# A decoder layer on eight cores: block 7 scored before block 5's attention, four z_a units stored raw, and threshold search in four-step trees

## Chip, cores and metric

The kernel runs on the 8 cores of one Trainium2 chip. Each core has TensorE (PE), VectorE (DVE), ScalarE (ACT), GpSimd (POOL) and SyncE (SP), the last of which only issues transfers here. The metric is device microseconds of the slowest core; lower is better. No data passes between cores.

## The reference, cut to what matters

```python
h = rmsnorm(x, norm_g) @ w_in     # q, k, v, q_idx, w_idx, k_idx, z_a, u, v_b, z_b, g_a, g_b
# mixer A, per block of 128 queries (2 prompts of 4096 positions, 8 heads of 128, 2 kv heads)
s = einsum('bthd,bsd->bths', q_idx, k_idx) * (128 ** -0.5)      # 16 index heads
score = einsum('bths,bth->bts', relu(s), w_idx)
score = where(s_pos <= q_pos, score, -inf)
idx = top_k(score, 256)
o_a = softmax(q . k[idx]) @ v[idx]
# mixer B: gelu, layernorm, a 128 x 128 spatial product per chunk
y_a = (o_a * silu(z_a)) @ w_proj_a
y_b = (o_b * silu(z_b)) @ w_proj_b
out = x + (sigmoid(g_a) * y_a + sigmoid(g_b) * y_b) @ w_out     # then a final rmsnorm
```

One sample row per core with a paged cache goes through the same layer.

## The kernel before

A core owns 8 blocks of 128 positions (`OWN` = 8), block i with up to 512(i + 1) keys to look at. The program of each engine is written out by hand; engines meet only in semaphores (`x.at(event)` is the count to wait for), and each engine runs its instructions in order. The stages are: projection of keys, the query projections, the attention stage (about 430 to 1050 us), the spatial mixer, the two branch products, the output product.

In the attention stage every block i goes through four steps.

1. **Scoring**, `idx_block(i)`: 8(i + 1) pairs of (512 keys, 2 of 16 position groups). For a pair PE makes two products of 512 columns (L925), ACT takes their relu over 1024 columns (L1334), and after every second pair PE sums over the heads into bank 4 (L944). ACT copies finished groups of 512 keys into `accs[i % 2]` (L1385); the last group is taken over by DVE (L1796) in `setup(i)`.
2. **Search**: DVE looks for the score that 256 keys reach, by halving an interval 16 times. `iterate(i, k)` computes the two possible next thresholds (L1814), counts the scores at or above the threshold (L1815, over 512(i + 1) columns), and picks one (L1818).
3. **Mask**, `mask(i)` (L1827): one pass writes `negm`. There is one `negm`, so it waits until attention i - 1 is through.
4. **Attention** i: for each of 8(i + 1) tiles PE makes a score product (L1059), adds the mask by a product (L1060), ACT takes exp (L1352), PE multiplies by the values (L1078). The second half (g = 1) uses bank 4 for its sums, so it waits for the next block's L1796. `normalise(i, g)` on DVE divides by the sum, `att_out(i, g)` on PE transposes (L1086), `out_copy(i, g)` on DVE stores.

PE's order is: score 0, then for each i: score i + 1, wait for mask i, attention i. For i of 3 to 6 (`ahead(i)`) the first two score products of attention i stand within the end of the scoring before it. DVE's order is: finish search i, mask i, setup i + 1, `before_norm[i]` = (a, b) steps of search i + 1 ahead of the two normalisations, out copies, the rest of search i + 1 (that is during scoring i + 2).

Scoring leaves PE time free, which is filled with 24 **filler units** of an independent projection, 48 products of 352, 352 and 321 columns each (three thirds): 16 for the gate g_a, stored as tanh in f32 (`spill_g`), and 8 for z_a, stored as silu in bf16 (`spill_z`). `units` = [0, 1, 2, 1, 2, 2, 3, 3] says how many are spread over the scoring of each block (`fill_step`, L979); two come early, behind scoring 1, and the 8 for z_a make the tail, between attention 6 and attention 7 (`fill_unit`, L885). ACT evicts each third (L1361, `third_out`) or, in the tail, applies silu (`tail_out`, L1376). POOL loads the weights, three buffers deep. After mask 7 SP reads all of z_a back in one transfer; DVE multiplies attention's output with it (L1922).

Behind attention 7 come the sample row of the spatial mixer (ACT L1427, DVE down to L1933) and products of v_b on PE (L1136); PE waits for L1933 ahead of eight small transposes (L1168).

Of the kernel before, what the change touches and what calls it, by code (L numbers as in the profile page):

```python
# [24 lines left out]
NIT = 16  # L25
UNIT = 2.0 ** -40
# [36 lines left out]
def emit(nc, table):  # L63
# [34 lines left out]
    spill_g = nc.dram_tensor("spill_g", [16, 128, TOK + 1], F32).ap()  # L98
# [43 lines left out]
    halving = small(o, 8 * NIT, F32).rearrange("p (k s) -> p k s", s=2); o += 8 * NIT  # L142
# [158 lines left out]
    zaT = buf(120.5, 16 * KB)  # L301
    uz = [buf(136.5 + i * 2, 2 * KB) for i in range(4)]
# [75 lines left out]
    in_za = sig("in_za", 16)  # L378
    in_ga = [sig("in_ga%d" % i, 16) for i in range(2)]
# [48 lines left out]
    def ahead(i):  # L428

        return 3 <= i < OWN - 1  # L430
# [9 lines left out]
    last_pair = {i: 8 * gnum[(min(i + 1, OWN - 1), min(i + 1, OWN - 1))] + 7 for i in range(OWN)}  # L440
    first_group_after = {i: gnum[(i + 2, 0)] for i in range(OWN - 2)}
# [3 lines left out]
    units = [0, 1, 2, 1, 2, 2, 3, 3]  # L445
# [3 lines left out]
    tail_unit = EARLY + sum(units)  # L449
# [28 lines left out]
    before_norm = [(1, 2), (1, 1), (1, 2), (2, 2), (2, 3), (2, 3), (3, 3)]  # L478
# [10 lines left out]
    def sp_program(sp):  # L489
# [25 lines left out]
        for f in range(16):  # L515
# [3 lines left out]
        for f in range(16, 24):  # L519
# [6 lines left out]
        sp.dma_start(out=zaT3, in_=spill_z.rearrange("f p t -> p f t")).then_inc(in_za.sem, in_za.up(0))  # L526
# [10 lines left out]
        for t in range(3):  # L537
            sp.wait_ge(out_sp[t].sem, out_sp[t].at(15))
# [18 lines left out]
    def pool_program(pool):  # L557
# [162 lines left out]
    def pe_program(pe):  # L720
# [207 lines left out]
        def idx_sum(i, kg, j):  # L928
# [33 lines left out]

        def fill_step(i, s):
# [20 lines left out]
        def idx_block(i):  # L984
# [4 lines left out]
            for m, (kg, j) in enumerate(pairs):  # L989
# [5 lines left out]
                if m == 2 and i >= 2:  # L995
                    att_out(i - 2, 1)
# [5 lines left out]
                if j % 2 == 1 and last:  # L1002
                    if ahead(i - 1):

                        pe.wait_ge(mask_dve.sem, mask_dve.at(i - 1))
                        pe.wait_ge(idx_act.sem, idx_act.at(last_pair[i - 1] - 1))
                        for tile in attn_tiles(i - 1)[:2]:
# [38 lines left out]
        def att_scores(i, g, kb):  # L1046
# [16 lines left out]
        def att_pv(i, g, kb):  # L1063
# [28 lines left out]
        for i in range(OWN):  # L1092
            if i + 1 < OWN:
# [147 lines left out]
    def act_program(act):  # L1241
# [113 lines left out]
        def third_out(f, t):  # L1355
# [813 lines left out]
```

## Time and profile before

| | |
|---|---|
| median of 3 runs | 1578.15 us (1577.56 to 1581.15) |
| the profiled execution | 1576.06 us, span of its slowest core (core 5) 1574.8 |
| spans of the 8 cores | 1568.5 to 1574.8 us, mean granted clock 0.986 to 0.990 |
| PE, DVE, ACT, POOL busy | 1487.8, 848.1, 747.1, 158.2 us |

All engine times below are of core 5, in us from the start of its span. A matmul's recorded length is its latency, so back to back matmuls overlap and PE busy counts only stretches without any; start to start is what a product costs.

### The profile page before, as it was taken

To read this page: it belongs to the slowest core of one execution; us is meant where nothing else is said; L and a number is where in the kernel's file an instruction comes from. 1 tells how busy PE (TensorE), PEld (TensorE's weight loads), DVE (VectorE), ACT (ScalarE), POOL (GpSimd) and SP (SyncE) were. 2 spreads that over 40 slices of the span, in tenths; PEclk is the share of its full clock that TensorE was granted. 3 is DMA by queue.
4 is the path that set the end of the run, shared out by engine and by line. 5 is a ranking of instruction groups with operands and counts; after the bars stand their busy time and mean duration, and the time that the engine had idled before them with its cause. 6 is when DMAs were issued, how large, how long until landed. Compare 5 with 4: busy or idle time off the path is not lost.

```text
span 1574.8 us, 30010 instructions; the slowest of 8 cores (1568.5 to 1574.8 us)
## 1 busy us (share of the span) xinstructions
PE 1487.8 (94%) x10866; PEld 855.5 (54%) x10866; DVE 848.1 (54%) x1513; ACT 747.1 (47%) x1226; POOL 158.2 (10%) x346
## 2 busy tenths in 40 slices
PE   4899989999988979999999999999999999999997
PEld 2566656666644434435454366554666666666443
DVE  2787740005776788888868889436301222232334
ACT  2766632220165879899999982563211100000212
POOL 1232231100010000000000001001000111110000
PEclk9899999999999989999999999999999999999999
DMA  8888735663235211111120214921344878883442
GB/s 175 270 255 262 234 78 85 103 95 54 42 48 97 45 28 22 34 32 23 37 46 11 54 19 81 178 78 28 69 79 75 136 147 157 149 151 77 181 161 108
DMA packets 46367, 157.71 MB, mean 100 GB/s; under 512 B 6393, under 2 KB 13068, under 8 KB 39951
## 3 DMA queue, kind: packets, MB, share of 16 engines
q0 software_dynamic: 28032, 89.68, 32.8%
q1 hardware_dynamic: 18194, 66.13, 12.9%
q8 instruction: 92, 1.51, 0.4%
q14 instruction: 49, 0.40, 0.1%
HBM read 197.17 MB, written 29.38 MB: 144 GB/s over the span
## 4 chain that ended last, share of the span: by engine, by line
PE 85%; DVE 6%; ACT 3%; issue 3%; DMA 2%; POOL 0%; DVEq 0%; ACTq 0%; POOLq 0%
PE psall L885 36%; PE psall L753 7%; PE psall L1218 7%; PE psall L925 6%; PE psall L979 5%; PE psall L1078 4%; PE psall L1059 4%; PE psall L1060 4%; PE psall L1136 4%; DVE arena L1815 3%; PE psall L944 2%; PE psall L754 2%; PE psall L725 2%; DMA arena<-wkvki 1%; ACT arena L1334 1%
## 5 line engine op out<-in xcount | busy, mean ns | idle before, releaser
L885 PE MATMUL psall<-arena 128*128 128x352 bf16 x3984 | 607.7, 309 | 4.4 <-DMA arena<-wpa 1.7
L885 PEld LDWEIGHTS psall<-arena 128*128 128x128 bf16 x3984 | 380.5, 98 | 187.8 <-issue 5.5
L1815 DVE TENSOR_SCALAR_CACHE_REDUCE arena<-arena 128x512 uint8<-128x512 f32 (+7 forms) x128 | 333.6, 2606 | 0.0
L1334 ACT ACTIVATE arena<-psall 128x1024 bf16<-128x1024 f32 x288 | 281.8, 1032 | 21.2 <-PE psall L925 17.6
L925 PE MATMUL psall<-arena 128*128 128x512 bf16 x576 | 170.5, 380 | 18.4 <-ACT arena L1334 14.9
L1352 ACT ACTIVATE arena<-psall 128x512 bf16<-128x512 f32 x288 | 169.9, 597 | 33.7 <-PE psall L1060 16.8
L753 PE MATMUL psall<-arena 128*128 128x512 bf16 x512 | 146.8, 387 | 13.6 <-ACT arena L1272 8.1
L979 PE MATMUL psall<-arena 128*128 128x352 bf16 (+1 forms) x672 | 139.9, 310 | 0.0
L1078 PEld LDWEIGHTS psall<-arena 128*128 128x128 bf16 x1152 | 86.5, 97 | 73.0 <-issue 12.0
L1059 PE MATMUL psall<-arena 128*128 128x512 bf16 x288 | 111.0, 385 | 4.4 <-DVE arena L1827 1.5
L1078 PE MATMUL psall<-arena 128*128 128x129 bf16 x1152 | 112.1, 220 | 2.7 <-ACT arena L1352 2.0
L754 PE MATMUL psall<-arena 128*128 128x128 bf16 x512 | 113.5, 222 | 0.0
L1218 PE MATMUL psall<-arena 128*128 128x512 bf16 x512 | 110.9, 379 | 0.0
L1459 ACT ACTIVATE arena<-psall 128x352 f32<-128x352 f32 (+1 forms) x48 | 18.4, 456 | 193.1 <-PE psall L885 193.0
L1060 PE MATMUL psall<-arena 128*128 128x512 bf16 x288 | 109.6, 381 | 0.0
L1969 DVE TENSOR_TENSOR arena<-psall,arena 128x352 f32<-128x352 f32 (+1 forms) x48 | 21.7, 507 | 147.9 <-PE psall L885 147.9
L753 PEld LDWEIGHTS psall<-arena 128*128 128x128 bf16 x512 | 50.7, 99 | 77.8 <-issue 23.2
L979 PEld LDWEIGHTS psall<-arena 128*128 128x128 bf16 x672 | 55.2, 97 | 65.0 <-issue 28.6
L925 PEld LDWEIGHTS psall<-arena 128*128 128x128 bf16 x576 | 45.8, 96 | 74.4 <-issue 58.7
L1218 PEld LDWEIGHTS psall<-arena 128*128 128x128 bf16 x512 | 50.0, 98 | 60.5 <-issue 0.8
L1502 DVE SCALAR_TENSOR_TENSOR arena<-arena 128x2048 bf16<-128x2048 f32 (+1 forms) x33 | 77.6, 2351 | 5.5 <-DVE arena L1498 5.2
L648 POOL DMA_DIRECT2D arena<-wfm x24 | 13.4, 558 | 540.2 <-PE psall L979 414.5
(290 smaller groups left out, 1413.9 us busy)
## 6 DMA issues: line engine op xcount, KB each, us to landing
arena<-x_all SPq DMA_DIRECT2D x40, 1024.0 KB, 7.7
arena<-wfm POOLq DMA_DIRECT2D x80, 512.0 KB, 6.6
arena<-spill_g SPq DMA_DIRECT2D x16, 512.5 KB, 8.5
arena<-wout POOLq DMA_DIRECT2D x16, 512.0 KB, 8.7
y_own<-arena POOLq DMA_DIRECT2D x8, 1024.0 KB, 4.4
spill_g<-arena SPq DMA_DIRECT2D x32, 176.0 KB, 3.0
knew<-arena POOLq DMA_DIRECT2D x32, 128.0 KB, 4.2
vnew<-arena POOLq DMA_DIRECT2D x32, 128.0 KB, 6.1
```

The source lines that it names most:

```text
L753: pe.matmul(ps[bKV][:, 0:512], lhsT=htb3[:, c, :], rhs=Wk3[:, c, 0:512], start=(c == 0), stop=(c == 15))
L754: ins = pe.matmul(ps[bKI][:, 0:128], lhsT=htb3[:, c, :], rhs=Wk3[:, c, 512:640], start=(c == 0), stop=(c == 15))
L885: ins = pe.matmul(ps[banks[t]][:, 0:SPL[t + 1] - SPL[t]], lhsT=w_c, rhs=src_c[:, SPL[t]:SPL[t + 1]], start=first, stop=last)
L925: ins = pe.matmul(ps[pa + u][:, 0:512], lhsT=qiT[:, t8 * 128:(t8 + 1) * 128], rhs=kiT_all[:, cols], start=True, stop=True)
L979: ins = pe.matmul(ps[unit_banks(f)[t]][:, 0:SPL[t + 1] - SPL[t]], lhsT=w3[:, c, :], rhs=hT3[:, c, SPL[t]:SPL[t + 1]], start=(c == 0), stop ...
L1059: pe.matmul(ps[bk][:, 0:512], lhsT=kT3[:, g, kb * 128:(kb + 1) * 128], rhs=qT3[:, 4 * g:4 * g + 4, tok], start=True, stop=False)
L1060: pe.matmul(ps[bk][:, 0:512], lhsT=negm[:, kb * 128:(kb + 1) * 128], rhs=identB4, start=False, stop=True).then_inc(att_pe.sem, att_pe.up(( ...
L1078: ins = pe.matmul(acc, lhsT=pt[:, u * 128:(u + 1) * 128], rhs=v4[:, kb, g, 0:129], start=(kb == 0 and u % 2 == 0), stop=(kb == nkb - 1), s ...
L1218: ins = pe.matmul(ps[banks[gi]][0:nparts, 0:512], lhsT=lhs_fn(c), rhs=v3(wo[gi][c // 4], 4)[:, c % 4, :], start=(c == 0), stop=(c == 15))
L1334: act.activation(out=Rb[n % 4], in_=psall[:, pa * 512:(pa + 2) * 512], func=AF.Relu).then_inc(idx_act.sem, idx_act.up(n))
L1352: act.activation(out=PT[n % 3], in_=ps[sbank(i, n - anum[(i, 0, 0)])][:, 0:512], func=AF.Exp, scale=SCALE).then_inc(att_act.sem, att_act.u ...
L1815: v = done(dve.tensor_scalar(out=jnk3[:, 0:span], in0=accs[i % 2][:, 0:span], scalar1=TC[:, k:k + 1], scalar2=0.5 - TOPK, op0=ALU.is_ge, o ...
```

## The change

Blocks 6 and 7 are scored back to back, ahead of attention 5; between attentions 5 and 6 lies one "middle" unit, and four units instead of eight stay in the tail. The number of units in the scoring of blocks 3, 4 and 5 is one higher each. The first four z_a units (16 to 19) are stored raw in f32 in a longer `spill_g`, and ACT takes their silu behind attention 7. DVE does all of search 6, then takes over block 7's last scores, sets up search 7, does four of its steps with a normalisation between, and then mask 6. In the search the 30 possible offsets of four steps are added to the threshold at once, and each step halves the list with one min/max instruction. Scores, masks and outputs are the same function as before. In the diff, lines that repeat the pattern are left out.

```diff
+N_RAW = 4
...
-    spill_g = nc.dram_tensor("spill_g", [16, 128, TOK + 1], F32).ap()
+    spill_g = nc.dram_tensor("spill_g", [N_RAW + 16, 128, TOK + 1], F32).ap()
...
+    reach = bs[:, 0:30]
+    node = [bs[:, 32:62], bs[:, 88:103], bs[:, 104:111], bs[:, 112:115], bs[:, 116:117]]
...
+    zraw = [buf(136.5 + i * 4, 4 * KB, F32) for i in range(N_RAW)]
...
-        return 3 <= i < OWN - 1
+        return 3 <= i < OWN - 2
+    def idx_before(i):
+        return OWN - 1 if i >= OWN - 3 else i + 1
+    def att_after(i):
+        return 0 if i == OWN - 2 else OWN - 3 if i == OWN - 1 else i - 1
+    def last_out(i):
+        return min(i - 2, OWN - 4)
...
-    units = [0, 1, 2, 1, 2, 2, 3, 3]
+    units = [0, 1, 2, 2, 3, 3, 3, 3]
...
-    tail_unit = EARLY + sum(units)
+    mid_unit = EARLY + sum(units)
+    tail_unit = mid_unit + 1
+
+    def subtree(root, reach, depth):
+        if depth == 1:
+            return [root]
+        return [root] + subtree(root + reach, reach / 2, depth - 1) + subtree(root - reach, reach / 2, depth - 1)
...
-    before_norm = [(1, 2), (1, 1), (1, 2), (2, 2), (2, 3), (2, 3), (3, 3)]
+    before_norm = [(4, 2), (1, 2), (3, 2), (2, 3), (3, 3), (1, 3), (4, 3)]
...
-        sp.dma_start(out=zaT3, in_=spill_z.rearrange("f p t -> p f t")).then_inc(in_za.sem, in_za.up(0))
+        sp.dma_start(out=zaT3[:, N_RAW:8, :], in_=spill_z[N_RAW:8].rearrange("f p t -> p f t")).then_inc(in_za.sem, in_za.up(0))
+        for t in range(3):
+            sp.wait_ge(out_sp[t].sem, out_sp[t].at(15 + N_RAW))
+        for q in range(N_RAW):
+            sp.dma_start(out=zraw[q], in_=spill_g[16 + q][:, 0:TOK]).then_inc(in_zr.sem, in_zr.up(q))
...
+        def middle_unit():
+            n, w3 = NF + mid_unit, v3(wfill[mid_unit % 3], 16)
+            pe.wait_ge(in_w[n % 3].sem, in_w[n % 3].at(n))
+            for t in range(3):
+                for c in range(16):
+                    ins = pe.matmul(ps[unit_banks(mid_unit)[t]][:, 0:SPL[t + 1] - SPL[t]], lhsT=w3[:, c, :], rhs=hT3[:, c, SPL[t]:SPL[t + 1]],
+                                    start=(c == 0), stop=(c == 15))
+                ins.then_inc(proj_pe.sem, proj_pe.up(n if t == 2 else (mid_unit, t)))
+                if t == 1:
+                    att_out(OWN - 3, 1)
...
+            if i == OWN - 2 and t in (1, 2):
+                pe.wait_ge(fill_act.sem, fill_act.at((mid_unit, t)))
...
-                pe.wait_ge(score_dve.sem, score_dve.at(i + 1))
+                pe.wait_ge(score_dve.sem, score_dve.at(idx_before(i)))
...
         for i in range(OWN):
-            if i + 1 < OWN:
+            if i <= OWN - 3:
...
                 idx_block(i + 1)
+                if i == OWN - 3:
+                    idx_block(i + 2)
...
+            elif i == OWN - 2:
+                middle_unit()
...
+            if f >= 16 and t == 2:
+                act.copy(out=sm[:, 24 + f - 16:25 + f - 16], in_=src[:, TOK - SPL[2]:TOK + 1 - SPL[2]])
+            if f >= 16:
+                ins = act.copy(out=unit_stage(f)[:, SPL[t]:SPL[t + 1]], in_=src)
...
+        for q in range(N_RAW):
+            act.wait_ge(in_zr.sem, in_zr.at(N_RAW - 1))
+            act.activation(out=zaT3[:, q, :], in_=zraw[q], func=AF.Silu)
+        act.activation(out=sm[:, 24:24 + N_RAW], in_=sm[:, 24:24 + N_RAW], func=AF.Silu).then_inc(za_act.sem, za_act.up(0))
...
         def iterate(i, k):
             span = 512 * (i + 1)
-            done(dve.tensor_scalar(out=nxt, in0=STEP[:, k, :], scalar1=TC[:, k:k + 1], scalar2=None, op0=ALU.add))
-            v = done(dve.tensor_scalar(out=jnk3[:, 0:span], in0=accs[i % 2][:, 0:span], scalar1=TC[:, k:k + 1], scalar2=0.5 - TOPK,
+            level = k % 4
+            t = node[4] if level == 0 else node[level][:, 0:1]
+            if level == 0:
+                done(dve.scalar_tensor_tensor(out=node[0], in0=reach, scalar=float(2.0 ** -k), in1=t.to_broadcast([128, 30]),
+                                              op0=ALU.mult, op1=ALU.add))
+            v = done(dve.tensor_scalar(out=jnk3[:, 0:span], in0=accs[i % 2][:, 0:span], scalar1=t, scalar2=0.5 - TOPK,
                                        op0=ALU.is_ge, op1=ALU.add, accum_out=cnt))
             dve.wait_ge(self_dve.sem, v)
-            v = done(dve.tensor_scalar(out=TC[:, k + 1:k + 2], in0=cnt, scalar1=nxt[:, 0:1], scalar2=nxt[:, 1:2], op0=ALU.min, op1=ALU.max))
+            n, first = 2 ** (4 - level) - 1, 0 if level == 0 else 1
+            v = done(dve.scalar_tensor_tensor(out=node[level + 1], in0=node[level][:, first:first + n], scalar=cnt,
+                                              in1=node[level][:, first + n:first + 2 * n], op0=ALU.min, op1=ALU.max))
...
         for i in range(OWN):
-            iterate_to(i, NIT)
-            mask(i)
+            if i != OWN - 2:
+                iterate_to(i, NIT)
+                threshold(i)
+                mask(i)
...
+            if i == OWN - 3:
+                iterate_to(i + 1, NIT)
+                threshold(i + 1)
+                last_scores(i + 2)
+                setup(i + 2)
+            ahead_of = i + 2 if i == OWN - 3 else i + 1
...
+                if i == OWN - 3 and g == 1:
+                    mask(i + 1)
                 normalise(i, g)
...
             out_copy(i, 0)
+            if i < OWN - 2:
+                iterate_to(ahead_of, k_of[ahead_of] + 1)
...
-        for cb in range(8):
+        for cb in list(range(N_RAW, 8)) + list(range(N_RAW)):
+            if cb == 0:
+                dve.wait_ge(za_act.sem, za_act.at(0))
```

## Rows read from the trace of the kernel before

**Rows 1.** The page, chain of work that ended last, by engine.

```profile
PE 85%; DVE 6%; ACT 3%; issue 3%; DMA 2%; POOL 0%; DVEq 0%; ACTq 0%; POOLq 0%
```

**Rows 2.** PE's waits in the attention stage: total us, times, longest.

```profile
PE psall L1038 <- DVE arena L1827: 7.3, 1, 7.3
PE psall L1059 <- DVE arena L1827: 1.5, 1, 1.5
```

**Rows 3.** By stretch: length, busy (instructions) of PE, PEld, DVE, ACT, POOL, clock, DMA.

```profile
493.90:525.60 31.70, 30.13 (x197) 14.31 (x196) 25.67 (x64) 26.69 (x32) 1.64 (x2) 1.00 0.20 51
538.10:572.10 34.00, 31.28 (x180) 10.26 (x180) 27.86 (x52) 32.81 (x38) 0.31 (x1) 1.00 0.03 12
572.10:579.40 7.30, 0.03 (x4) 0.04 (x2) 6.48 (x14) 0.00 (x0) 0.22 (x1) 0.64 0.61 95
579.40:598.80 19.40, 19.34 (x157) 11.75 (x158) 13.55 (x28) 14.33 (x24) 0.00 (x0) 0.87 0.00 1
598.80:642.80 44.00, 41.53 (x257) 16.66 (x256) 37.66 (x59) 41.63 (x49) 0.54 (x1) 1.00 0.14 34
666.90:717.90 51.00, 47.92 (x289) 17.24 (x290) 44.87 (x57) 49.51 (x58) 0.54 (x1) 1.00 0.12 29
745.40:806.10 60.70, 58.80 (x371) 24.29 (x369) 50.07 (x56) 58.52 (x70) 1.07 (x2) 1.00 0.17 42
806.10:838.90 32.80, 32.74 (x298) 20.26 (x296) 24.84 (x31) 28.96 (x50) 0.54 (x1) 1.00 0.14 22
838.90:907.60 68.70, 65.72 (x403) 24.97 (x401) 56.45 (x55) 66.68 (x79) 1.07 (x2) 1.00 0.16 37
946.10:1002.60 56.50, 56.50 (x388) 37.50 (x386) 52.97 (x48) 9.77 (x29) 6.40 (x12) 1.00 0.64 111
```

**Rows 4.** DVE in order of time, end of search 2: start, us, instruction.

```profile
578.01 1.02 DVE L1827 TENSOR_SCALAR arena<-arena 128x1536 bf16<-128x1536 f32 x1 [0.18 <-DVE arena L1823]
```

**Rows 5.** DVE in order of time, end of search 7.

```profile
999.32 2.35 DVE L1827 TENSOR_SCALAR arena<-arena 128x4096 bf16<-128x4096 f32 x1 [0.18 <-DVE arena L1823]
```

**Rows 6.** Groups by form, eviction of a filler third.

```profile
L1361 ACT ACTIVATE arena<-psall 128x352 f32<-128x352 f32 x32 | 15.0, 475 | 14.1 <-PE psall L885 14.1
```

**Rows 7.** DVE in order of time, one step of search 6.

```profile
853.27 3.94 DVE L1815 TENSOR_SCALAR_CACHE_REDUCE arena<-arena 128x3584 uint8<-128x3584 f32 x1
...
857.33 0.27 DVE L1818 TENSOR_SCALAR arena<-arena 128x1 f32<-128x1 f32 x1
857.70 0.23 DVE L1814 TENSOR_SCALAR arena<-arena 128x2 f32<-128x2 f32 x1
857.84 3.94 DVE L1815 TENSOR_SCALAR_CACHE_REDUCE arena<-arena 128x3584 uint8<-128x3584 f32 x1
```

**Rows 8.** Groups by form, a small instruction with one pointer scalar.

```profile
L1681 DVE SCALAR_TENSOR_TENSOR arena<-arena 128x1 f32<-128x1 f32 x8 | 1.8, 219 | 0.9
```

**Rows 9.** DVE in order of time, block 7's last scores to the first count.

```profile
909.13 0.69 DVE L1796 SCALAR_TENSOR_TENSOR arena<-psall,arena 128x512 f32<-128x512 f32 x1 [2.51 <-PE psall L944]
...
912.05 4.47 DVE L1815 TENSOR_SCALAR_CACHE_REDUCE arena<-arena 128x4096 uint8<-128x4096 f32 x1
```

**Rows 10.** DVE in order of time, behind attention 7.

```profile
1052.46 4.88 DVE L1922 TENSOR_TENSOR arena<-arena 128x1024 bf16<-128x1024 bf16 x8
...
1062.80 1.21 DVE L1933 TENSOR_TENSOR arena<-arena 1x1024 f32<-1x1024 f32 x1
```

**Rows 11.** PE in order of time, start of attention 7.

```profile
1006.43 0.39 PE L1078 MATMUL psall<-arena 128*128 128x129 bf16 x4 [0.75 <-ACT arena L1352]
```

**Rows 12.** ACT in order of time, behind attention 7.

```profile
1047.06 0.60 ACT L1352 ACTIVATE arena<-psall 128x512 bf16<-128x512 f32 x1
1052.61 1.28 ACT L1427 ACT_TABLE_LOAD   x1 [4.95 <-DVE arena L1917]
1053.90 0.63 ACT L1427 ACTIVATE arena<-arena 1x512 f32<-1x512 f32 x1
```

**Rows 13.** PE in order of time, behind attention 7.

```profile
1064.16 0.62 PE L1168 MATMUL psall<-arena 1*128 1x1 f32 x8
```

More of the change, by code:

```diff
@@ L438, in emit @@
     anum = {t: n for n, t in enumerate(atiles)}
[L440 to L445 removed]
+    last_pair = {i: 8 * gnum[(idx_before(i), idx_before(i))] + 7 for i in range(OWN)}
+    units = [0, 1, 2, 2, 3, 3, 3, 3]
     EARLY = 2
@@ L513, in sp_program @@
         sp.dma_start(out=kis_o, in_=ksv[:, 512:640]).then_inc(out_s.sem, out_s.up("kis"))
-        for f in range(16):
+        for f in range(16 + N_RAW):
             for t in range(3):
@@ L518, in sp_program @@
                 sp.dma_start(out=spill_g[f][:, SPL[t]:SPL[t + 1]], in_=unit_stage(f)[:, SPL[t]:SPL[t + 1]]).then_inc(out_sp[t].sem, out_sp[t].up(f))
-        for f in range(16, 24):
+        for f in range(16 + N_RAW, 24):
             sp.wait_ge(fill_act.sem, fill_act.at((f, 2)))
@@ L571, in pool_program @@
             pool.memset(pow2[:, k:k + 1], float(2.0 ** -(k + 1)))
-        for k in range(NIT):
-            pool.memset(halving[:, k, 0:1], float(2.0 ** -(k + 2)))
-            pool.memset(halving[:, k, 1:2], -float(2.0 ** -(k + 2)))
+        for k, v in enumerate(subtree(0.25, 0.125, 4) + subtree(-0.25, 0.125, 4)):
+            pool.memset(tree[:, k:k + 1], v)
         pool.memset(epsc[:, 0:1], 1e-6)
@@ L994, in idx_block @@
                     idx_sum(i, kg, j)
-                if m == 2 and i >= 2:
+                if m == 2 and 2 <= i < OWN - 1:
                     att_out(i - 2, 1)
@@ L1002, in idx_block @@
                 if j % 2 == 1 and last:
[L1003 to L1007, printed above, removed]
+                    a = att_after(i)
+                    if ahead(a):
+                        pe.wait_ge(mask_dve.sem, mask_dve.at(a))
+                        pe.wait_ge(idx_act.sem, idx_act.at(last_pair[a] - 1))
+                        for tile in attn_tiles(a)[:2]:
                             att_scores(*tile)
@@ L1410, in act_program @@
                             third_out(f, t)
+            elif i == OWN - 2:
+                for t in range(3):
+                    third_out(mid_unit, t)
             else:
-                assert tail_unit == 16
+                assert tail_unit == 16 + N_RAW
                 for f in range(tail_unit, 24):
@@ L1779, in bracket, with last_scores @@
             dve.wait_ge(self_dve.sem, v)
-            done(dve.tensor_scalar(out=bs[:, 0:2 * NIT], in0=halving.rearrange("p k s -> p (k s)"), scalar1=w0, scalar2=None, op0=ALU.mult))
-            v = done(dve.scalar_tensor_tensor(out=TC[:, 0:1], in0=w0, scalar=-0.5, in1=rmax, op0=ALU.mult, op1=ALU.add))
+            done(dve.tensor_scalar(out=reach, in0=tree, scalar1=w0, scalar2=None, op0=ALU.mult))
+            v = done(dve.scalar_tensor_tensor(out=node[4], in0=w0, scalar=-0.5, in1=rmax, op0=ALU.mult, op1=ALU.add))
             dve.wait_ge(self_dve.sem, v)
+        def last_scores(i):
+            last = slice(i * 512, (i + 1) * 512)
+            pn = pen[:, (i % 2) * 512:(i % 2 + 1) * 512]
+            dve.wait_ge(idx_pe.sem, idx_pe.at(("acc", 8 * gnum[(i, i)] + 7)))
+            dve.scalar_tensor_tensor(out=accs[i % 2][:, last], in0=ps[4][:, 0:512], scalar=UNIT, in1=pn, op0=ALU.mult,
+                                     op1=ALU.subtract if i > 0 else ALU.add).then_inc(score_dve.sem, score_dve.up(i))
         def setup(i):
@@ L1794, in setup @@
                 dve.tensor_reduce(out=rmax2, in_=smax, axis=AX.X, op=ALU.max)
-            dve.wait_ge(idx_pe.sem, idx_pe.at(("acc", 8 * gnum[(i, i)] + 7)))
-            ins = dve.scalar_tensor_tensor(out=ac[:, last], in0=ps[4][:, 0:512], scalar=UNIT, in1=pn, op0=ALU.mult,
-                                           op1=ALU.subtract if i > 0 else ALU.add)
-            ins.then_inc(score_dve.sem, score_dve.up(i))
+            if i < OWN - 1:
+                last_scores(i)
             dve.wait_ge(score_dve.sem, score_dve.at(i))
@@ L1822, in mask @@
             span = 512 * (i + 1)
-            v = done(dve.tensor_tensor(out=thr[:, i:i + 1], in0=TC[:, NIT:NIT + 1], in1=STEP[:, NIT - 1, 1:2], op=ALU.add))
-            dve.wait_ge(self_dve.sem, v)
             if i >= 1:
```

40 lines of the change are left out of this document (23 added, 17 removed).

## The prediction

> **What bounds the kernel now.** I read the profile from the whole to the place of the change. The chain of work that ended last comes first: TensorE (PE) has 85% of it, VectorE (DVE) 6% [rows 1]. So PE's time counts nearly everywhere, and something on DVE counts in some stretch. The waits of PE in the attention stage (430 to 1060 us) name that stretch: one wait of 7.3 us and one of 1.5 us, both for L1827, the mask that ends a block's threshold search [rows 2]. All other waits there are for ScalarE (ACT), short and many.
>
> The table by stretch shows how the stage is made [rows 3]. Scoring blocks 3, 4, 5, 6 and 7 take 34.0, 44.0, 51.0, 60.7 and 68.7 us, with ACT busy for 94 to 97% of each and PE at its clock of 2.4 GHz. Here ACT, with its relus, sets the pace, and units of the filler projection ride along on PE. From 572.1 to 579.4 PE has 0.03 us of work: block 2's mask starts at 578.01 [rows 4], 5.9 us after PE was done. The granted clock is 0.64 in that gap and 0.87 in the stretch behind it, so part of block 2's attention ran at the lower level, 1.2 GHz. Before attention 7 the eight tail units take 56.5 us at full PE, with ACT at 9.8: this is unhidden PE work, 7.06 us a unit. It also covers block 7's search; that mask starts at 999.32 and takes 2.35 [rows 5], and PE is through with the units at 1002.6. So there are two limits: DVE for block 2 (and just for block 3), PE in the tail with DVE less than 1 us behind it.
>
> **The change, part by part.**
> *Four tail units go.* The units in the scoring blocks rise from 14 to 17, one "middle" unit lies between attentions 5 and 6, four stay in the tail: 4 x 7.06 = -28.2, the middle one +7.06, net **-21.2**.
>
> *Three units go into blocks 3, 4, 5.* Rows give the price of a unit where ACT leads: block 7 less block 6 is 8.0 us for 8 pairs, so 1.0 a pair; block 6 less block 5 is 9.7, of which 8.0 are pairs: 1.7 for a unit; block 4 less block 3 gives 2.0 [rows 3]. That is more than ACT's eviction alone, three thirds of 0.475 = 1.4 [rows 6]. But PE fills up. Per pair PE has 0.43 of scores, 0.17 of sums and 0.142 for each filler step (1025 columns over 3 x 2.4 GHz). After the change blocks 3, 4 and 5 have 3.3, 3.9 and 3.2 steps a pair: 1.07, 1.15 and 1.06 us, about ACT's 1.0 and evictions. Block 2 already has 4.6 steps, 1.25 by this count, and took 31.7/24 = 1.32: two engines that wait for each other lose 0.04 to 0.07 a pair. With 1.12, 1.19 and 1.11 a pair the blocks take 36, 47.6 and 53.3: +2.3, +3.6, +2.3 = **+8.2**. Bounds: 3 x 1.4 = 4.2 if only the eviction is paid, 21.2 if nothing is hidden.
>
> *The tree of thresholds.* One search step is a count (3.94 for block 6), L1818 and L1814, start to start 4.57 [rows 7]. The next count starts 0.14 behind L1814's start, so three of four dropped L1814 save 0.14 each. The update becomes one scalar_tensor_tensor with one pointer scalar over 15, 7, 3 or 1 columns in place of L1818. No row has that shape; the nearest, L1681 with one column, took 0.219 [rows 8] against 0.272: -0.05. Fourteen more columns add 0.01 to 0.02 by the slope of the counts (512 columns in 4.47 - 3.94) [rows 7, 9]. A search of 16 steps saves 12 x 0.14 + 16 x 0.05 = 2.5. Bounds per step: -0.19 and, at the 0.61 that 1024 columns take in L1922 [rows 10], +0.3. I take 2.5.
>
> *Search 2 is through in time.* Its mask started at 578.01. It gains 2.5 from the steps, as much again (I count 1.5) because search 1 gains them too and setup 2 then goes right behind scoring block 2, and 3 us because DVE, which waited for PE's sums ahead of its normalisations, now counts there. It starts near 571 and is done by 572; PE comes at 572.1 + 2.3 = 574.4. The 7.3 us go, and block 3's 1.5 us too (its search starts 5 us earlier, its cover grows by 3.6): **-8.8**. What is late next is PE itself. Without the idle stretch the clock should stay high: attention 2 took 19.4 for 24 tiles, 0.81 each, attention 5 (32.8/48) 0.68; a mean of 0.87 of the clock over 19.4 us is 2.5 us lost at most, and since its start is a latency I take **-0.7**.
>
> *Order at the end.* PE: block 6, block 7, attention 5, middle unit, attention 6, four units, attention 7. DVE: search 6 in one go, last scores of 7, setup 7, search 7 with mask 6 in between. Put on a clock (all later events keep their lengths): block 6 starts at 745; block 7 follows at 806, attention 5 at 806 + 68.7 = 874.7, and it ends 32.8 later at 907.5. DVE: last_scores(6) at 806.1, first count 3.0 later as in block 7 (909.13 to 912.05) [rows 9], 16 x (4.57 - 0.16) = 70.6, so 880: block 7's scores are taken out at 881, and attention 5's second half, which needs that bank, comes at 892. Setup 7 takes the reduction over 3584 columns (an estimate: the 3.94 of a count over them), which no longer hides, and some 3 more: first count at 888; a step is 4.47 + 0.63 - 0.16 = 4.94. Four steps and one normalisation (1.2) bring mask 6 to 909.2; it takes 7/8 of block 7's 2.35 [rows 5] and normalise(5,1) ends at 912.6. PE reaches att_out(5,1), two thirds through the middle unit, at 907.5 + 4.7 = 912.2: **+0.4**. Behind it on PE stand the last third and attention 6, and the wait hides nothing. Mask 6, done by 911.3, is before attention 6 (915). Attention 6, 56 tiles at 0.68, ends at 954, the units at 982.5. DVE by then has 12 more steps (59.3) and two normalisations: mask 7 runs from 976 to 978.4. So **about 4 us of slack** stay ahead of attention 7, by this count more than before.
>
> *Small terms.* Raw copies cost ACT what tanh did, with a one-column copy more: three in block 7, 0.2 each, **+0.6**. Block 7 now follows block 6 without an attention, where the ACT handover costs 1 us once less; attention 6 starts cold, as attention 7 did, with 0.75 idle ahead of its first sums [rows 11]. They cancel: 0. The mask of block 6 before normalise(5,1) is in the clock above. SP's queue now loads four z units as before and four raw ones of 512 KB each, behind the wait for the last unit and mask 7; they have all of attention 7, some 44 us on the old clock, to land in.
> *Four Silu on ACT behind attention 7.* A table load of 1.28 and about 4 x 1.0, then Gelu's load of 1.28 [rows 12]: 1047.66 + 1.28 + 4.2 = 1053.1 on the old clock, when DVE is at its second product of eight (1052.46 + 0.61 each) [rows 10] and needs the result at its fifth, 1054.9. Gelu's result comes at 1055.9, wanted at 1057.35. Hidden, with 1.4 us to spare; without that cover it costs up to 5.5, as the DVE row chain ends in L1933 at 1064.0 where PE comes at 1064.16 [rows 13].
> By the Trainium skill ("ScalarE: Activation LUTs", What ACT_TABLE_LOAD costs) each switch costs a drain of about 1380 ns behind the 1283 ns load; two switches would put Gelu 2.8 us later and add an estimated 1.3 us. The trace disagrees so far: the activation starts 1.29 after the load does (1052.61, 1053.90).
>
> *Sum:* -21.2 + 8.2 - 8.8 - 0.7 + 0.4 + 0.6 = **-21.5**. The profiled execution took 1576.06 (its span 1574.8), which gives 1554.6. The median of the runs shown is 1578.15, 2.1 above; I forecast for it: 1578.15 - 21.5 = **1556.6**.
>
> **Rivals.** *(B) The fillers are not hidden.* The three units cost PE's whole 7.06 each, because in blocks 3 to 5 PE is level with ACT. For it: block 2 above. Against: block 6 has 2.7 steps a pair at 1.7 a unit. Sum -8.5: 1569.6. *(C) DVE becomes the bound of the end.* If the tree's step costs 0.3 more than I think, mask 6 is 20 steps later: +6 at attention 6, and 12 more steps (3.6) still fit the slack of mask 7. With +0.6 it is 12 and 3: about 1562 to 1570. For it: no row has the wide update, and search 6 and 7 now run back to back. *(D) Slower than before.* The same wait, attention 7's for mask 7: its slack is 4 us and the gain 21.5, so the DVE chain behind block 6's scores must be 26 us late: 32 steps of 0.8 more. A combine of 1.0 us has no row (the 1024-column product takes 0.61). From 0.8 on it decides; at 1.0 it is 1585. Between them, no change. *(E) ACT's Silu batch is late,* by a drain or a late load of the raw units: PE waits ahead of block 1's product in the gMLP, +1.3 to +5.5: 1558 to 1562. *(F) The move of block 7 does nothing* since the tail has another bound: PE idles where the four units were. Then only -8.8 + 8.2 remain, 1577.6; against it, mask 7 is no longer searched in the tail alone.
>
> **How the numbers follow.** Forecast (1552 to 1561) 0.69; B 0.07; C 0.12; E 0.04; D 0.03; F or a C of +20 us 0.03; the rest, below 1552, 0.02. The eviction-only price would give 1552.6, the half-clock term at its bound 1.8 less. The range, 1551 to 1569, leaves out D, F, most of B and the end of C. A change of 0.2%, 3.2 us, is about what a measurement can tell. Faster: 0.69 + 0.07 + 0.12 + 0.04 + 0.02 = 0.94; same 0.03; slower 0.03.
>
> **What the profile after would show.** PE's wait for the mask of block 2 gone and a granted clock of 1.00 through attention 2; blocks 3, 4, 5 at 36, 47.6 and 53; the tail at 28 us; block 7's first scores right behind block 6; mask 6 some 2 us behind attention 5; mask 7 before the last unit ends; the wide updates at 0.22 to 0.24. It is wrong if updates take over 0.4, if PE waits at attention 6 or 7 for L1827's successor, or if scoring blocks 3 to 5 grow by 7 us each.

## The result, and the profile after

The kernel after the change takes 1559.57 us (median of 5 executions, 1554.09 to 1575.31) against 1578.15 us before: a ratio of 0.9876, with a 95% interval of 0.9841 to 0.9911. By the ratio that is 19.6 us less (18.6 by the two medians, which are over all executions); the forecast was 21.5 us less, and the range of 1551 to 1569 holds the time. In a second comparison of the same two kernels the ratio was 0.9867 (0.9847 to 0.9886), 1555.5 us against 1577.0. Executions in which a whole die ran at a lowered clock, like the one of 1575.31 us, are left out of the ratios and of all times below.

The page of the profiled execution after (span of core 4, its own time 1558.09 us), head and chain by engine:

```profile
span 1557.0 us, 29963 instructions; the slowest of 8 cores (1547.1 to 1557.0 us)
PE 1485.2 (95%) x10866; PEld 859.6 (55%) x10866; DVE 830.0 (53%) x1417; ACT 753.8 (48%) x1232; POOL 158.8 (10%) x344
PE 91%; ACT 3%; issue 3%; DMA 1%; DVE 1%; POOL 0%; DVEq 0%; ACTq 0%; POOLq 0%
```

PE's own busy time is almost the old one (1487.8 before): of the 17.8 us between the two spans 15.2 are idle time of PE. In the chain DVE falls from 6% to 1% [rows 1]. PE's waits in the attention stage, core 4 (total us, times, longest), first three:

```profile
PE psall L948 <- ACT arena L1377: 11.2, 20, 1.2
PE psall L1117 <- ACT arena L1395: 2.0, 3, 1.0
PE psall L1098 <- ACT arena L1425: 1.5, 1, 1.5
```

No wait for a mask is left; both of [rows 2] are gone. The table by stretch is of core 3, whose granted clock was 1.00 in each of these stretches, with the columns of [rows 3]. In order: block 3, the handover, attention 2, blocks 4, 5, 6 and 7, attention 5, middle unit, attention 6, the tail up to ACT's last eviction.

```profile
533.20:570.10 36.90, 35.58 (x228) 15.66 (x229) 32.70 (x56) 34.18 (x41) 0.54 (x1) 1.00 0.17 39
570.10:570.80 0.70, 0.69 (x9) 0.60 (x9) 0.60 (x1) 0.23 (x1) 0.52 (x1) 1.00 0.00 0
570.80:587.90 17.10, 16.80 (x150) 10.34 (x151) 14.88 (x28) 14.12 (x24) 0.02 (x1) 1.00 0.23 43
587.90:636.10 48.20, 46.91 (x304) 22.15 (x304) 35.57 (x49) 43.49 (x52) 1.70 (x2) 1.00 0.23 52
658.50:712.30 53.80, 52.48 (x336) 23.35 (x335) 42.00 (x49) 51.25 (x61) 1.07 (x2) 1.00 0.21 47
739.80:801.10 61.30, 59.33 (x375) 24.25 (x372) 45.77 (x46) 58.86 (x71) 1.53 (x2) 1.00 0.18 41
801.10:870.00 68.90, 65.83 (x401) 24.81 (x398) 64.52 (x54) 67.20 (x82) 1.61 (x3) 1.00 0.22 47
870.00:902.80 32.80, 32.74 (x297) 20.21 (x295) 30.28 (x32) 29.27 (x51) 0.54 (x1) 1.00 0.13 23
902.80:910.00 7.20, 7.20 (x56) 4.87 (x54) 6.75 (x11) 0.91 (x2) 0.00 (x0) 1.00 0.14 50
910.00:948.20 38.20, 37.98 (x343) 23.59 (x342) 36.36 (x28) 33.52 (x58) 0.54 (x1) 1.00 0.12 20
948.20:976.60 28.40, 28.40 (x197) 18.79 (x194) 23.51 (x24) 4.92 (x13) 4.25 (x8) 1.00 0.72 126
```

From block 3's start to attention 7's first score product it was 538.1 to 1004.2 before, 466.1 us, and is 533.2 to 978.2, 445.0 us: **-21.1**. (The first figure is of core 5; core 3 before had 466.6.) Set against [rows 3]: block 3 +2.9; the wait behind it 7.3 to 0.7, -6.6; attention 2 19.4 to 17.1, -2.3; block 4 with its wait +2.5 (the block +4.2, the wait of 1.5 gone); block 5 +2.8; block 6 +0.6; block 7 +0.2; the middle unit +7.2; attention 6 -0.3 (38.5 before); the tail with the eviction behind it 58.1 to 30.0, -28.1. In blocks 3 to 5 PE is now busy 1.2 to 3.4 us longer than ACT, where it had been 0.1 to 1.6 us less.

DVE in order of time on core 3: mask 2, a step of search 6, then mask 6, then mask 7 (the rows that answer to [rows 4], [rows 7] and [rows 5]):

```profile
566.10 1.02 DVE L1899 TENSOR_SCALAR arena<-arena 128x1536 bf16<-128x1536 f32 x1 [0.18 <-DVE arena L1892]
...
813.43 3.95 DVE L1883 TENSOR_SCALAR_CACHE_REDUCE arena<-arena 128x3584 uint8<-128x3584 f32 x1
...
817.49 0.22 DVE L1887 SCALAR_TENSOR_TENSOR arena<-arena 128x3 f32<-128x3 f32 x1
817.83 3.95 DVE L1883 TENSOR_SCALAR_CACHE_REDUCE arena<-arena 128x3584 uint8<-128x3584 f32 x1
...
904.31 2.09 DVE L1899 TENSOR_SCALAR arena<-arena 128x3584 bf16<-128x3584 f32 x1 [0.18 <-DVE arena L1887]
...
970.54 2.35 DVE L1899 TENSOR_SCALAR arena<-arena 128x4096 bf16<-128x4096 f32 x1 [0.18 <-DVE arena L1892]
```

A step takes 4.40 from count to count, where it took 4.57. PE at the same place, core 3: the middle unit with the transposes ahead of its last third, attention 6's first score product, and attention 7's:

```profile
902.86 4.94 PE L992 MATMUL psall<-arena 128*128 128x352 bf16 x32
907.64 0.38 PE L1125 MATMUL psall<-arena 128*128 128x128 bf16 x4
907.86 2.35 PE L992 MATMUL psall<-arena 128*128 128x321 bf16 x16
910.05 0.38 PE L1098 MATMUL psall<-arena 128*128 128x512 bf16 x1
...
978.17 0.38 PE L1098 MATMUL psall<-arena 128*128 128x512 bf16 x1 [1.51 <-ACT arena L1425]
```

PE stops neither ahead of L1125 (the transposes of attention 5's second half) nor ahead of attention 6. Mask 7 is done at 972.9, PE wants it at 978.17: 5.3 us of slack (3.7 up to the end of the last unit at 976.6; between the two PE waits for ACT's last eviction, 1.51 us).

ACT behind attention 7, core 3, with the four new Silu, and DVE's products (they answer to [rows 12] and [rows 10]):

```profile
1021.63 1.28 ACT L1473 ACT_TABLE_LOAD   x1
1022.92 3.90 ACT L1473 ACTIVATE arena<-arena 128x1024 bf16<-128x1024 f32 x4
1026.73 0.19 ACT L1474 ACTIVATE arena<-arena 128x4 f32<-128x4 f32 x1
1026.93 1.28 ACT L1486 ACT_TABLE_LOAD   x1
1028.23 0.63 ACT L1486 ACTIVATE arena<-arena 1x512 f32<-1x512 f32 x1
```

```profile
1026.41 4.89 DVE L2008 TENSOR_TENSOR arena<-arena 128x1024 bf16<-128x1024 bf16 x8
```

Eight products run without a gap, so the Silu batch holds nobody up. Each activation starts 1.29 to 1.30 us after its table load does, which is the load's own 1.28.

Why did the first comparison give 2 us less than the second? In the profiled execution of after, core 4 took 9.9 us longer than core 3, 4.8 of it behind attention 7 (529.8 against 525.0 us). Two stretches of core 4, columns as above, the granted clock third from the end:

```profile
968.40:975.10 6.70, 6.70 (x40) 4.14 (x39) 6.08 (x8) 0.35 (x1) 0.00 (x0) 0.81 1.02 178
1219.50:1224.40 4.90, 4.90 (x31) 3.04 (x29) 1.35 (x3) 0.00 (x0) 0.53 (x1) 0.81 1.04 211
```

Cores 4 and 5 had seven such stretches of 5 to 7 us at 0.81, each at nearly the same moment on both; the first, near 968, was also on cores 6 and 7 (some 8 us), their only one; cores 0 to 3 had none. Core 4's six behind attention 7 last 29.7 us together, and 29.7 x 0.19 = 5.6 is enough for the 4.8 there. The rest of the 9.9 lies ahead of that, where the cores of the kernel before differ too (by up to 6.3 us over the whole span). No core of the profiled execution before had such a stretch. In the second comparison the same kernel had none in its profiled execution and took 1554.5. The four executions of after in the first comparison go the same way: their times are 1554.1, 1558.1, 1559.6 and 1565.5, and the lowest mean clock of a core in them is 0.987, 0.984, 0.984 and 0.980.

### The profile page after: what moved, and what is told of

Read it like the earlier page. It is cut to its first block, busy times and chain, and to the rows that moved or that the text cites. A ratio compares the mean times of both kernels' runs of the same rounds, so it can differ in the third digit from the quotient of the medians.

```text
span 1557.0 us, 29963 instructions; the slowest of 8 cores (1547.1 to 1557.0 us)
## 1 busy us (share of the span) xinstructions
PE 1485.2 (95%) x10866; PEld 859.6 (55%) x10866; DVE 830.0 (53%) x1417; ACT 753.8 (48%) x1232; POOL 158.8 (10%) x344
## 3 DMA queue, kind: packets, MB, share of 16 engines
q8 instruction: 92, 1.51, 0.4%
## 4 chain that ended last, share of the span: by engine, by line
PE 91%; ACT 3%; issue 3%; DMA 1%; DVE 1%; POOL 0%; DVEq 0%; ACTq 0%; POOLq 0%
PE psall L908 36%; PE psall L1014 8%; PE psall L948 8%; PE psall L776 7%; PE psall L1261 6%; PE psall L1117 4%; PE psall L1098 4%; PE psall L1099 4%; PE psall L1179 4%; PE psall L967 3%; PE psall L777 2%; PE psall L748 2%; DMA arena<-wkvki 1%; ACT arena L1377 1%; PE psall L841 0%
## 5 line engine op out<-in xcount | busy, mean ns | idle before, releaser
L908 PE MATMUL psall<-arena 128*128 128x352 bf16 x3792 | 584.8, 311 | 2.4 <-DVE arena L1648 1.7
L1014 PE MATMUL psall<-arena 128*128 128x352 bf16 (+1 forms) x816 | 161.6, 311 | 0.0
L776 PEld LDWEIGHTS psall<-arena 128*128 128x128 bf16 x512 | 50.3, 98 | 76.7 <-issue 21.1
L1289 ACT ACTIVATE arena<-arena 128x2048 bf16<-128x2048 f32 (+1 forms) x33 | 64.2, 1944 | 7.9 <-DMA arena<-x_all 7.9
```

The costliest lines, as they stand in the source:

```text
L776: pe.matmul(ps[bKV][:, 0:512], lhsT=htb3[:, c, :], rhs=Wk3[:, c, 0:512], start=(c == 0), stop=(c == 15))
L908: ins = pe.matmul(ps[banks[t]][:, 0:SPL[t + 1] - SPL[t]], lhsT=w_c, rhs=src_c[:, SPL[t]:SPL[t + 1]], start=first, stop=last)
L1014: ins = pe.matmul(ps[unit_banks(f)[t]][:, 0:SPL[t + 1] - SPL[t]], lhsT=w3[:, c, :], rhs=hT3[:, c, SPL[t]:SPL[t + 1]], start=(c == 0), stop ...
```

## The experiments

All times are medians. The experiments ran in three groups (1 to 4, 5 to 8, 9 to 12), each on a chip of its own, with the kernel before beside it (1577.0, 1576.6 and 1575.0 us). The diffs are against the kernel after, but for 5, 9 and 10, which change the kernel before; they are cut to what matters.

**1. The kernel after once more**, to see whether the stretches at 0.81 come with the change.

> The changed kernel as it is, as the yardstick of this group. My account: 1555 to 1560, on cores whose clock stays at 2.4 GHz outside the starved stretches 1547 to 1553. If the 0.81 clock that cores 4 to 7 showed in the last units and the branch products is tied to the change, it shows again there and only there; if it is chance of a run, some cores of either die show it or none.

Measured: 1555.5 us, 0.9867 (0.9847 to 0.9886), all cores of the profile at a mean clock of 0.988 to 0.991. The stretches do not come with the change each time: from 940 us on, where all of them lay, the profiled execution above is the only one of this case's fourteen that has any. Whether the change makes them likelier stays open. Unless said otherwise, further differences are taken from this 1555.5.

**2. The old search step in the new order.**

```diff
-            t = node[4] if level == 0 else node[level][:, 0:1]
+            done(dve.tensor_scalar(out=nxt, in0=STEP[:, k, :], scalar1=TC[:, k:k + 1], scalar2=None, op0=ALU.add))
...
-            v = done(dve.scalar_tensor_tensor(out=node[level + 1], ...
+            v = done(dve.tensor_scalar(out=TC[:, k + 1:k + 2], in0=cnt, scalar1=nxt[:, 0:1], scalar2=nxt[:, 1:2], op0=ALU.min, op1=ALU.max))
```

> The changed kernel with the old search step. My account: a step is 0.15 us longer, mask 2 still comes before PE, mask 6 comes 20 steps or 3 us later and PE waits that long in the middle unit, mask 7 stays inside its slack: +3 against the changed kernel, near 1556 to 1561. Rival (DVE is the real bound, the tree carries the gain): the wait for mask 2 is back with 3 us or more and attention 7 waits as well: +8 or more.

Measured: 1560.7 us, 0.9897 (0.9881 to 0.9914): 5.1 us of the gain are the tree's. Two waits that the kernel after doesn't have, from PE's waits of core 6 in 590 to 645 us and in 905 to 925 us:

```profile
PE psall L969 <- DVE arena L1907: 1.4, 1, 1.4
PE psall L1127 <- DVE arena L1907: 2.1, 1, 2.1
```

L1907 is `normalise`. The second is the wait that the prediction had expected with the tree (+0.4, at the transposes in the middle unit); the first, at the head sums of block 4, it had not named. Mask 2 was in time even with the old step: the new numbers of steps on DVE, with the 2.9 us by which block 3 is longer now, are enough for that (experiment 9 has the step numbers without the longer block, and 2.9 us of wait are left). The whole middle stretch, attention 5's end to attention 6's first score, took 10.8 us against 7.1, and block 4 49.7 against 48.3: 3.7 + 1.4 is the 5.1. The 3.7 is more than the wait of 2.1. PE on core 6 behind the wait, with the last third of the middle unit, and the stretch from the transposes on:

```profile
919.06 4.02 PE L994 MATMUL psall<-arena 128*128 128x321 bf16 x16
...
918.84:923.00 4.16, 4.16 (x21) 2.54 (x22) 4.16 (x3) 0.00 (x0) 0.00 (x0) 0.59 0.02 4
```

The same 16 products took 2.35 us in the kernel after. The granted clock fell behind the stop, to 0.59 over 4.16 us, so most of it at the lower level, and that is the other 1.7.

**3. Three units back from blocks 3 to 5 into the tail.**

```diff
-N_RAW = 4
+N_RAW = 1
...
-    units = [0, 1, 2, 2, 3, 3, 3, 3]
+    units = [0, 1, 2, 1, 2, 2, 3, 3]
```

> The changed kernel with units [0, 1, 2, 1, 2, 2, 3, 3]: the three units of blocks 3, 4 and 5 are back in the tail (7 there), only one is raw. My account: the tail +21.2, blocks 3 to 5 shorter by 10.1 (what the trace of the changed kernel shows against before), so +11. Rival (the fillers are not hidden): 0. If a unit cost no more than its eviction, +17.

Measured: 1568.05 us, 0.9944 (0.9931 to 0.9958): +12.5. Three units cost 3 x 7.06 = 21.2 in the tail, so in the blocks they cost 21.2 - 12.5 = 8.7. The trace agrees: from the first to the last scoring product, blocks 3, 4 and 5 take 32.1, 44.0 and 50.1 us here (core 2), and 35.2, 47.0 and 52.8 in the kernel after (core 3), 8.8 more. But in the kernel before block 4 took 42.9 by this count, not 44.0. With two units in it and the new order of DVE, PE waits there on all eight cores for `normalise` (L1911); core 6:

```profile
PE psall L967 <- DVE arena L1911: 1.1, 1, 1.1
```

The third unit hides this wait. So block 4 grew by 4.1 against the kernel before, and taking the unit out gives back only 3.0.

**4. Block 7 scored in its old place**, behind attention 5, with five tail units, three of the z_a units raw and no middle unit.

```diff
-                if i == OWN - 3:
-                    idx_block(i + 2)
...
-            elif i == OWN - 2:
-                middle_unit()
...
-                iterate_to(i + 1, NIT)
-                threshold(i + 1)
-                last_scores(i + 2)
-                setup(i + 2)
```

> The changed kernel in the old order: attention 5 between the scoring of 6 and 7, no middle unit, five units in the tail, three raw. My account: search 7 can start only behind block 7's scores and takes 88 us with its normalisations, PE has 74 us of work there, so attention 7 waits 15 us for mask 7: +15 against the changed kernel, 5 to 7 less than before. Rival (moving block 7 does nothing, the units in the blocks and the tree are the gain): 0.

Measured: 1572.8 us, 0.9978 (0.9969 to 0.9988): +17.3. PE's wait, core 1, and three stretches of it: the units, the wait, attention 7's start.

```profile
PE psall L1093 <- DVE arena L1884: 18.5, 1, 18.5
```

```profile
940.90:976.00 35.10, 35.10 (x244) 23.44 (x242) 33.49 (x26) 6.13 (x17) 4.79 (x9) 1.00 0.64 116
976.00:994.90 18.90, 0.39 (x4) 0.07 (x3) 17.83 (x15) 2.70 (x6) 1.06 (x2) 0.60 0.95 161
994.90:1000.40 5.50, 5.50 (x22) 2.70 (x23) 0.07 (x1) 2.45 (x5) 0.00 (x0) 0.50 0.64 194
```

With the short tail and the old order, PE stands 18.5 us for mask 7 and then restarts at half its clock. That is what scoring block 7 earlier buys, and rival F is out. No run has the new order with the long tail; but with eight units PE did not wait for mask 7 at all [rows 2], so there was no such wait to win.

**5. The tree in the kernel before.** The new `iterate`, `threshold` and `subtree`, nothing else.

> The kernel before with the new search step alone. My account: mask 2 comes 4 us earlier, so PE waits 3.3 us instead of 7.3, the wait for mask 3 goes; -5.5 against before, 1572. Rival (the tree carries most of the gain): -10 or more. Rival (nothing): 0.

Measured: 1572.8 us against 1576.6, 3.8 less; two of its eight executions were at 1576.7 and 1593.1, and with them the ratio of 0.9997 (0.996 to 1.0034) doesn't tell it from no change. The profile does: the wait for mask 2 falls from 7.3 to 4.8, by the 2.5 that the steps of one search save, and the 1.5 for mask 3 is gone: 4.0 together. Search 1's saving, which the expectation counted too, does not show.

```profile
PE psall L1041 <- DVE arena L1839: 4.8, 1, 4.8
```

**6. and 7. One and three more counts at the end of search 7**, against the 5.3 us of slack. By the traces they bring mask 7 later by 4.6 and 13.8 us, counted from mask 6.

```diff
                 iterate_to(i, NIT)
+                for _ in range(3 if i == OWN - 1 else 0):
+                    v = done(dve.tensor_scalar(out=jnk3[:, 0:4096], in0=accs[1][:, 0:4096], scalar1=node[4], scalar2=0.5 - TOPK,
+                                               op0=ALU.is_ge, op1=ALU.add, accum_out=cnt))
```

> The changed kernel with one more count of 4096 columns (4.7 us with its gaps) at the end of search 7, its result unused. The trace of the changed kernel has mask 7 ready 5.3 to 6 us ahead of attention 7. My account: 0. Rival (DVE already sets the start of attention 7): +4.7.

Measured: 1554.25 us, 0.9857 (0.9836 to 0.9878), no more than after.

> The same with three more counts, 14 us. My account: the slack of 5.3 to 6 is eaten and attention 7 starts 8 to 9 later: +8 to +9. Rival (DVE already sets it): +14; rival (more slack than I read): less than 8.

Measured: 1564.4 us, 0.9923 (0.9906 to 0.9941): +8.9. PE's wait, the page's core:

```profile
PE psall L1098 <- DVE arena L1899: 10.3, 1, 10.3
```

The slack is real: it holds 4.6 us, and of 13.8 us what lies past 5.3, 8.5, is paid about in full (the wait of 10.3 stands in place of the 1.5 for ACT).

**8. A fourth unit into block 7**, three in the tail.

```diff
-N_RAW = 4
+N_RAW = 5
...
-    units = [0, 1, 2, 2, 3, 3, 3, 3]
+    units = [0, 1, 2, 2, 3, 3, 3, 4]
```

> The changed kernel with a fourth unit in block 7's scoring and a fifth raw unit, three units left in the tail. My account: the tail -7.1, block 7 +2 to +2.9, and 0.5 to 1 us of mask 7's slack is left: -4 to -5 against the changed kernel, about 1550 to 1553. Rival (the units in the blocks are paid in full when PE is level with ACT): 0. Rival (mask 7 or the fifth raw load comes late): -2 or worse.

Measured: 1553.8 us, 0.9858 (0.9836 to 0.988): 1.7 less than after by time, 1.4 by the ratios, whose intervals overlap; so time alone neither shows a gain nor rules out 4. The trace says why it is small. Here is a wait of 3.0 in place of the 1.5 for ACT, and behind it the start of attention 7 on core 6 and on core 4:

```profile
PE psall L1098 <- DVE arena L1899: 3.0, 1, 3.0
...
977.20:982.80 5.60, 5.54 (x23) 2.78 (x24) 0.14 (x1) 2.48 (x5) 0.45 (x1) 0.50 0.92 174
979.60:985.00 5.40, 4.94 (x40) 2.86 (x42) 0.25 (x1) 4.03 (x8) 0.56 (x2) 1.00 0.72 105
```

From block 6's first score to attention 7's end core 4 takes 3.1 us less than core 3 of the kernel after: block 7 costs 2.7 more, the tail saves 7.1 and the wait takes 1.5 back. Behind the same wait of 2.96 core 6 ran at half clock and takes only 0.6 less; on cores 2, 5 and 7, where the clock fell for a shorter time, it is 1.7 to 2.1.

I had held the slack for a fixed one. But behind attention 6 DVE still has a normalisation, four steps and the mask, some 24 us that start with attention 6's end, and a tail of three units lasts 21. Shortening the tail shortens the cover of a chain that moves with it.

**9. and 10. The wait for mask 2, taken apart in the kernel before.** Only the numbers of steps ahead of the normalisations, and one more behind the first out copy; then the same with the tree.

```diff
-    before_norm = [(1, 2), (1, 1), (1, 2), (2, 2), (2, 3), (2, 3), (3, 3)]
+    before_norm = [(4, 2), (1, 2), (3, 2), (2, 3), (3, 3), (2, 3), (3, 3)]
...
             out_copy(i, 0)
+            if i < OWN - 2:
+                iterate_to(i + 1, k_of[i + 1] + 1)
```

> The same without the tree, the step numbers alone. My account: mask 2 about 5 us earlier, a wait of 2 to 3 us left, mask 3 in time: -5 to -7 against before, 1571. Rival (the step numbers do nothing, since DVE waits for PE's sums anyway): 0.

Measured: 1568.5 us, 0.9962 (0.9948 to 0.9976): -6.5 by the medians, -6.0 by the ratio. What is left of the wait:

```profile
PE psall L1038 <- DVE arena L1827: 2.9, 1, 2.9
```

> The kernel before with the new search step and the new number of steps ahead of the normalisations and the out copies for blocks 0 to 4, nothing else. The tree alone left 4.8 us of the wait for mask 2 (7.3 before). My account now: the tree and the idle stretches of DVE that the new numbers fill are about equal parts of what brings mask 2 forward, so together the wait is at most 1 us, mask 3 is early, no half clock: -8 to -9 against before, 1568. Rival (the tree alone has done what can be done): -4, 1573.

Measured: 1565.9 us, 0.9942 (0.9929 to 0.9956): -9.1. No mask is waited for; one wait of 1.1 us for DVE takes its place, L1851, which is `normalise`, at the head sums of block 4 as in experiments 2 and 3:

```profile
PE psall L947 <- DVE arena L1851: 1.1, 1, 1.1
```

**11. and 12. Versions beyond after.** The first is 8 with search 7 one step further ahead (`before_norm[5]` = (1, 4)) and the transposes of attention 5 behind the middle unit (`t == 2` for `t == 1`). The second spreads the units as [0, 1, 2, 2, 2, 3, 4, 4].

> Five raw units with the fourth unit in block 7's scoring, and now five steps of search 7 instead of four ahead of mask 6, with the transposes of attention 5 behind the whole middle unit instead of two thirds of it. With four steps attention 7 waited 3.0 us for mask 7, as normalise(6,1), four steps and the mask need 24 us behind attention 6. My account: three steps and the mask need 19, the tail has 21, the wait goes and mask 6 stays inside the middle unit: -3 against the four-step version, 1551. Rival (mask 6 becomes late and attention 6 waits what attention 7 saves): 0.

Measured: 1551.94 us, 0.9859 (0.9844 to 0.9874). The wait for mask 7 is gone, but a step has moved ahead of `normalise(5,1)`, and PE waits for that at the middle unit, 2.2 us on every core (core 2 is shown). Behind it cores 2, 4, 6 and 7 ran some 2 to 4 us near half clock, and their stretch from attention 5 to attention 7's end is 1.3 longer than that of the other four:

```profile
PE psall L1125 <- DVE arena L1911: 2.2, 1, 2.2
```

> As the one before, but with two units in block 4 (its third cost 4.3) and a fourth one in block 6 as well. My account: block 4 -4.3, block 6 +2.9, so -1.4 more: 1549.5. Rival (a fourth unit costs block 6 as much as the third cost block 4): 0 against the one before.

Measured: 1553.6 us, 0.9861 (0.9846 to 0.9877), no better than 11: block 6 with four units took 66.1 us against 61.3, more than block 4 saved (4.3). They are 3.6 and 1.9 us below after by time, but the kernel before was 2.0 faster in this group too, and by their ratios they are 1.3 and 0.9 us below its 0.9867, with intervals that overlap; whether either beats it stays open.

## Why the prediction was right, and where it was off

The main theory was that the time lay in PE: four unhidden units fewer in the tail, their work taken up under ACT's scoring, and a DVE chain that keeps ahead. It holds: -21.1 in the stretch against -21.5 forecast. That the two lie so close is in part luck: the units cost 1.7 more than forecast and 0.7 of the waits stayed, while attention 2 gave back 1.6 more and the 0.4 at the middle unit did not come. Term by term:

- **Four tail units go, a middle one comes (-21.2).** Right: -28.1 and +7.2 = -20.9.
- **Three units in blocks 3 to 5 (+8.2).** Mis-sized: +2.9, +4.2 and +2.8 = **+9.9**; by experiment 3, 8.7, and the 1.1 between the two is the wait for `normalise` in block 4, which the new order of DVE brings and the third unit hides. The mechanism, two engines that are level and wait for each other, is the one named. The blocks came out at 36.9, 48.2 and 53.8, where 36, 47.6 and 53.3 were forecast: over PE's 1.07, 1.15 and 1.06 a pair they lose 0.08, 0.06 and 0.06, where 0.04 to 0.05 was put in. (That price came from block 2's 4.6 steps a pair, which hold for 21 of its 24 pairs, set against its time over all 24.) The evictions alone (4.2) would have been far too little. Rival B (21.2) falls.
- **Waits for masks 2 and 3 (-8.8).** 8.8 of waits went, 0.7 of handover came in place: -8.1. I had mask 2 near 571, 32.9 us behind block 3's start; on core 3 it starts at 566.1, 32.9 behind. The parts were not the ones counted: the tree takes 2.5 off the wait for mask 2, not 4.0 (experiment 5), and the step numbers 4.4, 7.3 to 2.9, not 3 (experiment 9). In the kernel before the step numbers alone are worth 6.0 to 6.5, the tree alone 3.8, both 9.1: either one removes the 1.5 for mask 3, which counts only once.
- **Half clock in attention 2 (-0.7).** Mis-sized: **-2.3**. With 19.4 to 17.1, nearly the whole bound of 2.5 was lost time, and taking its start for a latency was wrong. The granted clock is 1.00 in this stretch now; the 0.87 of [rows 3] had been the better witness: 19.4 x 0.13 = 2.5.
- **Wait at the middle unit (+0.4).** It did not come. Mask 6 starts at 904.3 on core 3, 1.5 behind attention 5's end, about as forecast (909.2 on a clock where attention 5 ends at 907.5), and `normalise(5,1)` was just in time: it ends at 907.48, and PE's transposes start at 907.64. With some 0.17 us more a step (experiment 2) PE waits 2.1 and loses 3.7. The step was at its edge.
- **The search step (-0.16).** 4.40 for 4.57; the update at 0.22 to 0.26 by the means of its groups, core 4, 430 to 1040 us (a single one of 1.49 lifts the 261; the others of 3 columns took 0.22):

```profile
L1887 DVE SCALAR_TENSOR_TENSOR arena<-arena 128x3 f32<-128x3 f32 x32 | 8.3, 261 | 3.3
L1887 DVE SCALAR_TENSOR_TENSOR arena<-arena 128x15 f32<-128x15 f32 x32 | 7.5, 234 | 3.4
L1887 DVE SCALAR_TENSOR_TENSOR arena<-arena 128x1 f32<-128x1 f32 x32 | 7.0, 219 | 3.3
```

Rivals C and D, which needed 0.3 and 0.8 more a step, fall. C's mechanism exists: experiment 2 is a small case of it, at the middle unit.

- **Slack of mask 7 (about 4).** 3.7 as the prediction counted it, up to the last unit's end; 5.3 up to PE's first product for attention 7. Experiments 6 and 7 show that it is a slack: 4.6 us more cost nothing, 13.8 cost 8.9. D's mechanism exists; its price only starts there.
- **Silu on ACT (0).** Hidden: Gelu's result is there at 1029.56, DVE takes it up at 1031.30: 1.7 to spare, where 1.4 was forecast. Rival E falls. By the Trainium skill ("ScalarE: Activation LUTs", What ACT_TABLE_LOAD costs) each switch drains for about 1380 ns more; here the activations follow the loads by 1.29 and 1.30, so this trace does not bear that out.
- **Block 7's three copies (+0.6).** Block 7 took 68.9 for 68.7, +0.2; too small to be told from the rest.

Not shown by any run: what starts the stretches at 0.81. By the Trainium skill ("TensorE: Matmul & The Clock Gate", Seeing it yourself) a die goes to 13/16 of its clock once a third core runs dense matmuls, and stays there while they last. The level agrees, 0.81. The rest agrees less: the stretches are 5 to 8 us long within work that stays dense for hundreds of us, only the first was on all four cores of the die, and the other six on two of them.

## What to carry to other kernels

Ask of each stretch which wait ends last, and price a move by that: PE work hidden under an ACT-bound stage cost 1.7 to 2.0 of its 7.1 us a unit while PE had room, and 2.7 to 4.8 once PE was level. Price a stop of PE by more than its length: 2.1 us of wait cost 3.7 (experiment 2). Work that covers a chain can be cut only as far as the chain is moved ahead, and a slack found in a profile is not fixed if the chain's start moves with what is cut. Two cures can remove the same wait, which then counts once; run each alone before crediting it.

## What was not expected of the hardware

Some cores of one die, at the same moments, ran 5 to 8 us at a clock of 0.81 in dense PE parts, in one execution and not in the next; by the sum above it cost the slowest core some 5 us behind attention 7. Behind a stop of 18.5 us came 5.5 us of work at half clock (experiment 4). A stop of 2.1 us had 4.2 us at 0.59 behind it (experiment 2). Behind equal stops of 2.96 us one core ran 5.6 us at 0.50 and another, in the same execution, at 1.00 (experiment 8). The mean of 261 ns for an update over 3 columns, against 234 over 15, is that of one long one among 32: the other 31 took 0.22 us each, and this one, on core 4 as on the two other cores looked at (0 and 3), 1.5:

```profile
512.38 1.49 DVE L1887 SCALAR_TENSOR_TENSOR arena<-arena 128x3 f32<-128x3 f32 x1
```

What held it up no run shows.
